# The last half's RMS norm: square sums with tokens on partitions, inverted as 128x4 values, spread along columns by TensorE into PSUM

## The edit

The last four squares of the last half go to four buffers of their own, and no longer through GpSimd's sum. For the sum, the squares are the stationary operand, 128 tokens at a time, and one column of `ones` the moving one: 5 x 4 matmuls leave the means as 128x4 values, token on partition. ScalarE takes their root (scaled by 1/1024), VectorE inverts them and multiplies them into an identity (`diag`, 128x4x128); two matmuls of `ones` with `diag` lay rstd of the 512 tokens along the columns of banks 1 and 2, on all partitions. VectorE reads bank 1; ScalarE copies bank 2 to SBUF for GpSimd. VectorE makes six of the eight results (five before), GpSimd two (three before), and the order of stores follows.

```diff
-LATE = {..., (3, 1): 2}
+LATE = {..., (3, 1): 4}
-DVE_HALF_1 = 5
+DVE_HALF_1 = 6
-RESULT_ORDER = [(0, k) for k in range(KT)] + [(1, k) for k in (4, 5, 6, 1, 7, 2, 0, 3)]
+RESULT_ORDER = [(0, k) for k in range(KT)] + [(1, k) for k in (4, 5, 6, 2, 7, 3, 0, 1)]
...
+    late_sq = [place(f"late_sq{s}", [P, HALF], at(76 + 2 * s)) for s in range(4)]
+    diag = place("diag", [P, 4, P], at(84))
...
 # GpSimd
-            nc.gpsimd.memset(eps[:], EPS).then_inc(made, 1)
+            nc.gpsimd.memset(eps[:, 1:2], EPS / D_MODEL ** 2).then_inc(eps_made, 1)
+            pool.wait_ge(eps_made, 1)
+            nc.gpsimd.memset(eps[:, 0:1], EPS).then_inc(made, 1)
...
-            pool.wait_ge(rstd_done, 8)
+            pool.wait_ge(rstd_copied, 1)
             for n in range(DVE_HALF_1, KT):
...
 # ScalarE
-                nc.scalar.activation(sq[n % 2][:], h[:, k, cols], ACT.Square).then_inc(sq_done, 1)
+                nc.scalar.activation((late_sq[n - KT + LATE[(norm, hf)]] if alone else sq[n % 2])[:], h[:, k, cols], ACT.Square).then_inc(sq_done, 1)
-                if norm == 3 and hf and n >= DVE_HALF_1:
-                    nc.scalar.activation(hg[:, k, cols], h[:, k, cols], ACT.Copy, scale=gain[:, 3, k:k + 1]).then_inc(x_gain, 1)
...
-                            root_of(3, 1)
+                            for n in range(DVE_HALF_1, KT):
+                                k = K_ORDER[1][n]
+                                nc.scalar.activation(hg[:, k, HALF:], h[:, k, HALF:], ACT.Copy, scale=gain[:, 3, k:k + 1]).then_inc(x_gain, 1)
+                                if n == DVE_HALF_1:
+                                    act.wait_ge(ssq, 8)
+                                    nc.scalar.activation(root_4[:], bank[0][:, 0:4], ACT.Sqrt, bias=eps[:, 1:2],
+                                                         scale=1.0 / D_MODEL ** 2).then_inc(root, 1)
+                            act.wait_ge(rstd_spread, 2)
+                            nc.scalar.activation(rstd[:, HALF:], bank[2][:], ACT.Copy).then_inc(rstd_copied, 1)
...
 # VectorE
-                dve.wait_ge(rstd_done, 7 + hf)
+                if hf == 0:
+                    dve.wait_ge(rstd_done, 7)
                 nc.vector.scalar_tensor_tensor(out=hg[:, k, cols], in0=h[:, k, cols], scalar=gain[:, 3, k:k + 1],
-                                               in1=rstd[:, cols], op0=ALU.mult, op1=ALU.mult).then_inc(x_out, 1)
+                                               in1=bank[1][:] if hf else rstd[:, cols], op0=ALU.mult, op1=ALU.mult).then_inc(x_out, 1)
...
-                    invert(3, 1)
+                    dve.wait_ge(root, 8)
+                    nc.vector.reciprocal(inv_4[:], root_4[:]).then_inc(inv_made, 1)
+                    dve.wait_ge(inv_made, 1)
+                    nc.vector.tensor_tensor(diag[:], ident[:].unsqueeze(1).to_broadcast([P, 4, P]),
+                                            inv_4[:].unsqueeze(2).to_broadcast([P, 4, P]), ALU.mult).then_inc(diag_made, 1)
+                    dve.wait_ge(rstd_spread, 1)
...
 # TensorE
+            def last_norm():
+
+                late = LATE[(3, 1)]
+                pe.wait_ge(sq_sum, adds_before(3, 1) + KT - 1 - late)
+                for n in range(late + 1):
+                    if n:
+                        pe.wait_ge(sq_done, 16 * 3 + 8 + KT - late + n)
+                    squares = late_sq[n - 1] if n else acc[1]
+                    for c in range(4):
+                        last = nc.tensor.matmul(bank[0][:, c:c + 1], squares[:, c * P:(c + 1) * P], ones[:, 0:1],
+                                                start=n == c == 0, stop=n == late, skip_group_check=True)
                 last.then_inc(ssq, 1)
+                pe.wait_ge(diag_made, 1)
+                for b in (1, 2):
+                    nc.tensor.matmul(bank[b][:], ones[:], diag[:].rearrange("p c t -> p (c t)"), start=True, stop=True).then_inc(rstd_spread, 1)
...
             ffn(1)
-            sum_squares(3, 1)
+            last_norm()
```

More of the change, by code:

```diff
@@ L317 @@
 NORM_BANK = ((6, 7), (3, 4), (6, 7), (3, 4))
-LATE = {(0, 0): 0, (0, 1): 0, (1, 0): 0, (1, 1): 0, (2, 0): 0, (2, 1): 0, (3, 0): 0, (3, 1): 2}
+LATE = {(0, 0): 0, (0, 1): 0, (1, 0): 0, (1, 1): 0, (2, 0): 0, (2, 1): 0, (3, 0): 0, (3, 1): 4}
 def adds_before(norm, hf):
@@ L352, in build @@
     sink = place("sink", [P, B_HEADS], 1472)
-    eps = place("eps", [P, 1], 1504)
+    eps = place("eps", [P, 2], 1504)
     gate_bias = place("gate_bias", [P, 4], 1536)
@@ L404, in build @@
     sq = [place(f"sq{s}", [P, HALF], at(214 + 2 * s)) for s in range(2)]
+    late_sq = [place(f"late_sq{s}", [P, HALF], at(76 + 2 * s)) for s in range(4)]
+    diag = place("diag", [P, 4, P], at(84))
+    inv_4 = place("inv_4", [P, 4], at(86))
+    root_4 = place("root_4", [P, 4], at(86) + 32)
     qs = [place("q0", [P, SEQ], at(0)), place("q1", [P, SEQ], at(4))]
@@ L511, in build @@
         x_gain = sem("x_gain")
+        eps_made = sem("eps_made")
+        inv_made = sem("inv_made")
+        diag_made = sem("diag_made")
+        rstd_spread = sem("rstd_spread")
+        rstd_copied = sem("rstd_copied")
         x_out = sem("x_out")
@@ L870, in _ @@
             act.wait_ge(made, 1)
-            nc.scalar.activation(gate_bias[:, 0:1], eps[:], ACT.Copy)
+            nc.scalar.activation(gate_bias[:, 0:1], eps[:, 0:1], ACT.Copy)
             def split_high(u, parity, slot, free=None):
@@ L900, in square @@
                         act.wait_ge(g_done[1], FT * (norm // 2 + 1))
-                if n >= 2:
+                alone = n >= KT - LATE[(norm, hf)]
+                if n >= 2 and not alone:
                     act.wait_ge(sq_sum, base + max(1, n - 2))
[L903 to L908, removed]
-                nc.scalar.activation(sq[n % 2][:], h[:, k, cols], ACT.Square).then_inc(sq_done, 1)
+                elif n < 2 and (norm, hf) != (0, 0):
+                    act.wait_ge(sq_sum, base - 1 + n)
+                nc.scalar.activation((late_sq[n - KT + LATE[(norm, hf)]] if alone else sq[n % 2])[:], h[:, k, cols], ACT.Square).then_inc(sq_done, 1)
                 if norm == 1:
@@ L1891, in sum_squares @@
             def sum_squares(norm, hf):
-                out = bank[NORM_BANK[norm][hf]][:]
-                late = LATE[(norm, hf)]
                 pe.wait_ge(made, 2)
[L1896 to L1900, removed]
+                pe.wait_ge(sq_sum, adds_before(norm, hf) + KT - 1)
+                nc.tensor.matmul(bank[NORM_BANK[norm][hf]][:], ones[:], acc[hf][:], start=True, stop=True).then_inc(ssq, 1)
+            def last_norm():
[8 more added lines that the diff above has]
+                                                start=n == c == 0, stop=n == late, skip_group_check=True)
                 last.then_inc(ssq, 1)
+                pe.wait_ge(diag_made, 1)
+                for b in (1, 2):
+                    nc.tensor.matmul(bank[b][:], ones[:], diag[:].rearrange("p c t -> p (c t)"), start=True, stop=True).then_inc(rstd_spread, 1)
             def distance_biases():
```

## What the kernel has to compute

```python
def rms_norm(x, g):
    x32 = x.astype(jnp.float32)
    y = x32 * lax.rsqrt(jnp.mean(x32 * x32, axis=-1, keepdims=True) + EPS)
    return (y * g.astype(jnp.float32)).astype(x.dtype)

# hybrid_layer
h = x + 0.5 * swiglu(rms_norm(x, ffn1_norm), ...)
...                                     # attention mixers and their merge
h = h + 0.5 * swiglu(rms_norm(h, ffn2_norm), ...)
# reference
return rms_norm(h, final_norm)
```

## Baseline

| what | value |
|---|---|
| median of 3 runs | 2087.05 us (2086.81 to 2088.5) |
| profiled execution, its own time | 2088.57 us |
| its span | 2086.8 us |
| PE / DVE / ACT / POOL busy | 97% / 67% / 38% / 9% |
| last FFN matmul issued | 2062.08 us |
| first result of the last half starts on VectorE | 2075.79 us |

### Its profile

The page is one execution under the profiler, slowest core; times in us unless marked ns, Lnnn a source line. Parts: engine busy times, 40 slices in busy tenths (PEclk is TensorE's granted clock), DMA queues, the critical chain, the costliest instruction groups (busy, mean ns, idle before and its releaser), DMA issues.

```text
span 2086.8 us, 26480 instructions
## 1 busy us (share of the span) xinstructions
PE 2033.2 (97%) x9404; PEld 1650.6 (79%) x9404; DVE 1402.8 (67%) x2333; ACT 789.5 (38%) x1479; POOL 183.5 (9%) x160
## 2 busy tenths in 40 slices
PE   7999999999999999999998999999999999999996
PEld 5878888888887777777776888887788888888884
DVE  4977666666988455566886443458876676666976
ACT  6343333234455243443545112134333333334453
POOL 4000000000022000142440000012000000000012
PEclk9999999999999999999999999999999999999998
DMA  5223323257535111001113111123233233266433
GB/s 177 81 93 110 106 104 103 90 191 255 162 126 201 37 41 41 31 31 41 46 46 152 41 51 50 51 81 117 82 116 106 95 107 106 92 216 242 142 100 108
DMA packets 83868, 217.41 MB, mean 104 GB/s; under 512 B 9179, under 2 KB 9215, under 8 KB 81824
## 3 DMA queue, kind: packets, MB, share of 16 engines
q1 hardware_dynamic: 69568, 164.66, 23.3%
q10 hardware_dynamic: 12544, 46.16, 6.2%
q0 software_dynamic: 1632, 4.98, 0.7%
HBM read 160.68 MB, written 55.08 MB: 103 GB/s over the span
## 4 chain that ended last, share of the span: by engine, by line
PE 89%; DVE 6%; ACT 2%; issue 1%; POOL 1%; DMA 1%; DVEq 0%; SPq 0%; ACTq 0%; POOLq 0%
PE bank L1915 19%; PE bank L1917 19%; PE bank L1916 19%; PE bank L1871 9%; PE bank L1873 9%; PE bank L1872 9%; PE bank L2066 1%; PE bank L2103 1%; PE bank L2079 1%; POOL acc L779 1%; PE bank L2135 0%; DMA h<-xT 0%; PE bank L2116 0%; DVE op_l L1336 0%; DVE sp L1695 0%
## 5 line engine op out<-in xcount | busy, mean ns | idle before, releaser
L1915 PE MATMUL bank<-B_h,op_h 128*128 128x512 f32 x624 | 247.3, 396 | 14.1 <-DVE op_l L1336 9.0
L1871 PE MATMUL bank<-xh,wh 128*128 128x512 f32 x640 | 257.1, 402 | 0.0
L1915 PE MATMUL bank<-T_h,op_h 128*128 128x512 f32 x640 | 249.8, 390 | 1.9 <-ACT rstd L921 1.1
L1872 PE MATMUL bank<-xl,wh 128*128 128x512 f32 x640 | 250.4, 391 | 0.0
L1873 PE MATMUL bank<-xh,wl 128*128 128x512 f32 x640 | 250.2, 391 | 0.0
L1916 PE MATMUL bank<-T_l,op_h 128*128 128x512 f32 x640 | 249.4, 390 | 0.0
L1917 PE MATMUL bank<-T_h,op_l 128*128 128x512 f32 x640 | 249.3, 390 | 0.0
L1917 PE MATMUL bank<-B_h,op_l 128*128 128x512 f32 x624 | 244.9, 392 | 0.0
L1916 PE MATMUL bank<-B_l,op_h 128*128 128x512 f32 x624 | 244.7, 392 | 0.0
L1915 PE MATMUL bank<-gs_h,op_h 128*128 128x512 f32 x616 | 240.9, 391 | 0.7 <-DVE gs_l L1370 0.7
L1916 PE MATMUL bank<-gs_l,op_h 128*128 128x512 f32 x616 | 240.0, 390 | 0.0
(11 more groups left out here) (197 smaller groups left out, 3517.7 us busy)
## 6 DMA issues: line engine op xcount, KB each, us to landing
gr<-g_ops SPq DMA_DIRECT2D x154, 256.0 KB, 2.7
raw<-stream SPq DMA_DIRECT2D x56, 512.0 KB, 3.5
gate<-ffn_in SPq DMA_DIRECT2D x44, 512.0 KB, 4.0
up<-ffn_in SPq DMA_DIRECT2D x44, 512.0 KB, 4.9
g_ops<-tT SPq DMA_DIRECT2D x78, 256.0 KB, 2.0
g_ops<-gb SPq DMA_DIRECT2D x58, 256.0 KB, 5.0
A<-ffn_down ACTq DMA_DIRECT2D x6, 1536.0 KB, 7.5
h_spill<-h ACTq DMA_DIRECT2D x32, 256.0 KB, 2.2
```

What stands on the lines that cost most here:

```text
L1871: nc.tensor.matmul(out, wh[slot][:, cols], hi, start=first, stop=False)
L1872: nc.tensor.matmul(out, wh[slot][:, cols], lo, start=False, stop=False)
L1915: nc.tensor.matmul(out, op_h[slot][:, cols], hi, start=first, stop=False, skip_group_check=True)
```

## Measured

New time over old: 0.9978, so close to no change.

The changed kernel takes 2083.73 us (median of 17 runs, 2081.86 to 2085.7) against 2088.15 us before (17 runs, 2085.94 to 2090.42): 4.4 us less, ratio 0.9978 with a 95% interval of 0.9971 to 0.9985. The forecast was 2080.1 us with a range of 2078.0 to 2083.0: the right direction, and 63% of the forecast 7 us.

A forecast was written before the change was run, and what follows sets the result against it. TensorE sets the pace up to the last FFN matmul, then one chain ends the kernel. First result 6.0 us earlier at 2069.8, VectorE gains 7.7, stores give part back: 7 net, 2080.1 us, range 2078.0 to 2083.0.

The forecast's parts named there:

- forecast 7 us: Whole kernel: net gain counted after SyncE and the DMA engines give back part of VectorE's 7.7 us, giving 2080.1 us.
- The 1.29: VectorE's last results before the change: 6.44/5 = 1.29 us per result beside GpSimd.
- the groups before it keep up with squares that arrive every 0.7: sums at 2066.9: Small matmuls for the sum: only the last group of four, about 0.95 us, follows the last square near 2065.8.
- the terms as written, 2065.8 and 0.95: End of the sums: last square ends near 2065.8, then the last group of four small matmuls costs about 0.95 us.
- worst case: Chain's end: low clock, groups cost 1.9, sums end near 2071.5, bank reads still take 1.29; time 2086.9 us.
- The 1.7: First spreading matmul, before VectorE's first result: 1.7 us, from 1.25 per call plus a start.

## Looking back

### Why the gain came, and why it was 4.4 us and not 7

**The measured outcome, 2088.15 to 2083.73 us, has two causes: VectorE's results read one of their operands from PSUM, and the sum, root and reciprocal ahead of them became shorter.** With the kernel before left alone but for VectorE's last five results, which read the reciprocal root from a PSUM bank instead of SBUF, the time fell by 2.6 us. With the whole change in place except that VectorE reads SBUF, it fell by 2.4. Together that makes 5.0, against 4.4 for the change as a whole; each ratio is uncertain by about 0.001, or 2 us, so the two agree, and how the gain divides is known only roughly (counted from the other side, putting the operand back into SBUF cost 1.4). In the two profiles the shorter way ahead of the results is 1.4 us from the start of the last four adds to the root (9.26 before, 7.85 after) and 0.8 from the root to the first result (4.18, then 3.37). What the split of six results to two, instead of five to three, adds by itself no run shows.

**The results: right, and larger than said.** The forecast took 0.7 to 0.8 us for a result that reads a bank beside GpSimd, against 1.29 for one that reads SBUF. It measured 0.67 (six in 4.04 us). It also held in the kernel before with only the place of the operand changed, with GpSimd at work for nearly all of the time: five in 3.38 us instead of 6.44. The 1.29 was misread, without harm to the sum: it is not the price of a result beside GpSimd, but the mean of three that took about 1.7 us there and two that took 0.7 after GpSimd had finished. From the first result to the end of the span the changed kernel takes 8.84 us (2082.5 - 2073.66) against 11.01 before (2086.8 - 2075.79), 2.2 less; the forecast had counted 1 us net. That GpSimd's last result, and not VectorE's, would then end the chain was right too: 2078.52 against 2077.70.

The Trainium skill, SBUF — State Buffer, section "Who interferes with whom", says that a VectorE instruction with two SBUF inputs contends with a GpSimd instruction that reads SBUF, and one with at most one SBUF input does not, outside the two-port modes. The traces agree: with both tensors in SBUF the results beside GpSimd take 1.7 us, with one of them in PSUM 0.68. GpSimd was slowed too: with VectorE on two SBUF tensors its first instruction took 1.26 us and the two behind it 1.70 each, with VectorE on the bank all three took 1.27.

**The step that failed: "the groups before it keep up with squares that arrive every 0.7: sums at 2066.9".** The sum takes five groups of four small matmul calls, one for each of the last four squares and one for the rest, and the forecast charged only the last group. One group had been priced at 0.95 us, rightly (at full clock 16 calls took 3.71, so four 0.93). But groups of 0.95 us can't keep up with squares every 0.7, and they don't start with the add either: TensorE has FFN matmuls until 2064.28, and then 20 calls ahead of it. 2064.28 + 20 x 0.23 = 2068.9 at the earliest, 2 us late. The 0.95 and the 0.7 stood in the rows; the end of the FFN did not, for the last FFN matmul had been put at 2062.08, 1.9 us too early. An estimate of each: had TensorE been free by then, five groups of 0.95 behind a first square at 2063.71 would end at 2067.5, 0.6 late through the pace alone; the end of the FFN adds the other 1.4. With 12 of the 20 calls left out (and the squares of three tiles with them) the kernel took 2080.83 us, and its root started 4.54 us after the last adds began, close to the forecast's 4.55 (2066.9 less 2062.35; the terms as written, 2065.8 and 0.95, give 4.40). With all 20 at full clock it started after 6.40. The queue costs 1.9 us.

**What was missing besides: half clock.** The prediction had it only in its worst case, and charged it to all small calls. In the profile of the changed kernel the granted clock fell to 0.5 (1.2 GHz) at 2067, with TensorE busy all along with one-column matmuls; the root started 1.45 us later than at full clock, the first spreading matmul kept VectorE waiting 2.2 us instead of 1.2, and since the second one was slow too, GpSimd started 2.4 us behind the first result instead of 1.5. In a second profile only the spreading matmuls were hit. With 128 moving columns in the small calls the clock stayed at 1.0 to the last result in both profiles, its mean over the span was higher in every run of the two kernels measured side by side (0.994 to 0.996 against 0.991 to 0.993), and the time was 1.5 us lower than the changed kernel's beside it (2081.99 against 2083.53). So the half clock costs about 1.5 us on average; in the first profile it was about 3 (20.06 us from the last adds to the end, against 16.93 with 128 columns). Why one moving column brings it about is not shown. The Trainium skill, TensorE: Matmul & The Clock Gate, Part 1, describes these two levels, the lower for an idle array. The trace agrees on the levels (6 instructions in a microsecond instead of 12); in the first profile the fall came while TensorE was busy, in the second after it had been idle for 0.9 us.

**The balance.** Between the start of the last four adds and the first result the forecast had 7.45 us (2069.8 - 2062.35), and the profile shows 11.22 (2073.66 - 2062.44): 3.8 too many. Of these 3.3 lie ahead of the root (1.9 queue, 1.4 clock), and nearly all of the rest is the spreading matmul, 2.1 instead of 1.7. (The 1.7 had been taken from wide matmuls of the kernel before, most of which ran at half clock too.) The stretch behind the first result gave 1.2 back. That leaves the 2.6 us that were missing. What replaced the root and the reciprocal brought little in itself: the 4.18 us from root to first result (2075.79 - 2071.61) became 3.37 (2073.66 - 2070.29), since root, reciprocal and diagonal are short (0.26, 0.18, 0.69) but each hands over to another engine, and the spread takes 2.1 at half clock.

### What to carry to other kernels

If VectorE and GpSimd run elementwise work with two SBUF tensors each at the same time, put one of VectorE's operands into PSUM, if a bank is free: one ScalarE copy of 0.6 us took VectorE's five results from 6.44 to 3.38 us here. Before small matmuls are called cheap, count them: find when TensorE comes free, multiply the calls by what one takes, and compare with when the last operand is ready. And where one-column matmuls stand before wide ones, look at the granted clock of that stretch; 128 moving columns instead of one cost next to nothing here (3.74 us against 3.71 for 32 instructions, 0.1 us to the root), and the kernel was 1.5 us faster.

### What the runs showed that was not expected

- The granted clock halved behind one-column matmuls that left no gap in TensorE's row: 0.54 in the microsecond from 2067, with 12 instructions in the microsecond before it and 6 in the one behind. It came 2.8 us after the FFN's end in this profile and 5.5 us after it in another of the same kernel, there with TensorE idle for the last 0.9 us.
- The end of the FFN, whose matmuls no edit here touches, moved by 2.5 us between profiles (last adds from 2061.71 to 2064.24). A difference of 1 to 2 us at the end of such a kernel is read from a common point near the end, or from many runs on the same chip.
- The kernel before has the clock's luck too: its wide float32 sums ran mostly at 0.5 in its profile, with the root 9.26 us behind the start of the last four adds, and at 1.0 in that of the kernel with only the operand moved, 7.57 behind it, for the same instructions. The first row is from the kernel before, the second from the other:

```profile
2068.00:2069.00 1.00, 1.00 (x3) 0.48 (x2) 0.00 (x0) 0.20 (x1) 0.00 (x0) 0.50 0.69 260
2068.00:2069.00 1.00, 1.00 (x4) 0.52 (x3) 0.00 (x0) 0.20 (x1) 0.00 (x0) 1.00 0.69 260
```
